# Two-layer hybrid decoder: pool up-projections moved in front of the Strassen pairs, gate sums finished in place, two sets of weight blocks

**Trace summary.** The page is one execution under the profiler, slowest core; times in us unless marked ns, Lnnn a source line. Parts: engine busy times, 40 slices in busy tenths (PEclk is TensorE's granted clock), DMA queues, the critical chain, the costliest instruction groups (busy, mean ns, idle before and its releaser), DMA issues.

```text
span 1979.4 us, 32127 instructions
## 1 busy us (share of the span) xinstructions
PE 1866.6 (94%) x12727; PEld 1755.6 (89%) x12727; DVE 1114.2 (56%) x1696; ACT 595.2 (30%) x1055; POOL 910.4 (46%) x839
## 2 busy tenths in 40 slices
PE   6999999999999899999989999999999989999995
PEld 5898989898798899999989979989888989998995
DVE  4354666664177435875454546666623773389417
ACT  6223444543123111211262335444511331111102
POOL 3242443342137777844354333343412586777334
PEclk9999999999999999999999999999999999999997
DMA  5213221054714124462141141122474132344522
GB/s 217 97 48 128 73 66 63 27 182 146 275 31 152 38 97 155 140 204 96 33 156 54 45 169 50 40 67 67 162 251 155 52 119 86 117 163 154 162 67 89
DMA packets 110800, 222.32 MB, mean 112 GB/s; under 512 B 13782, under 2 KB 37638, under 8 KB 109996
## 3 DMA queue, kind: packets, MB, share of 16 engines
q1 hardware_dynamic: 74496, 137.54, 21.3%
q10 hardware_dynamic: 36156, 82.74, 11.8%
HBM read 169.22 MB, written 51.48 MB: 111 GB/s over the span
## 4 chain that ended last, share of the span: by engine, by line
PE 64%; DVE 16%; ACT 6%; POOL 5%; issue 5%; DMA 2%; ACTq 1%; DVEq 0%; SPq 0%; POOLq 0%; PEld 0%
PE PS L710 30%; PE PS L740 9%; PE PS L851 5%; PE PS L779 4%; PE PS L688 4%; DVE MX L1892 3%; POOL WL L568 3%; PE PS L836 2%; DVE PTL L1880 2%; POOL WH L566 2%; ACT PB L1401 2%; PE PS L801 2%; ACT PTH L1194 1%; PE PS L871 1%; PE PS L812 1%
## 5 line engine op out<-in xcount | busy, mean ns | idle before, releaser
L566 POOL CAST WH<-RAW 128x512 fp32r<-128x512 f32 (+2 forms) x224 | 177.6, 793 | 617.7 <-DMA RAW<-in_wstream 617.5
L568 POOL TENSOR_TENSOR WL<-RAW,WH 128x512 fp32r<-128x512 f32 (+2 forms) x224 | 292.1, 1304 | 18.1
L622 POOL TENSOR_SCALAR PB<-PB,RC 128x128 f32<-128x128 f32 (+7 forms) x128 | 95.7, 748 | 306.9 <-DVE RC L1874 306.9
L1401 ACT ACTIVATE PB<-PS,NB 128x128 f32<-128x128 f32 (+7 forms) x128 | 94.9, 742 | 158.5 <-DVE NB L1893 158.3
L779 PE MATMUL PS<-XH,WH 128*128 128x344 f32 x384 | 126.3, 329 | 2.4 <-DVE QRAW L1845 1.4
L779 PE MATMUL PS<-XL,WH 128*128 128x344 f32 x384 | 122.6, 319 | 0.0
L779 PE MATMUL PS<-XH,WL 128*128 128x344 f32 x384 | 122.6, 319 | 0.0
L568 POOL TENSOR_TENSOR WL<-BLK,WH 128x512 fp32r<-128x512 f32 x80 | 115.3, 1441 | 6.4
L710 PE MATMUL PS<-XH,WH 128*128 128x344 f32 x528 | 116.2, 328 | 1.9 <-ACT SGB L1443 1.2
L710 PE MATMUL PS<-XL,WH 128*128 128x344 f32 x528 | 113.2, 323 | 0.0
L710 PE MATMUL PS<-XH,WL 128*128 128x344 f32 x528 | 113.1, 323 | 0.0
(11 more groups left out here) (339 smaller groups left out, 5192.6 us busy)
## 6 DMA issues: line engine op xcount, KB each, us to landing
RAW<-in_wstream SPq DMA_DIRECT2D x172, 256.0 KB, 2.7
PAGES<-in_pages SPq DMA_DIRECT2D x128, 320.0 KB, 5.0
BLK<-in_wstream SPq DMA_DIRECT2D x64, 256.0 KB, 3.9
spill_p<-PST ACTq DMA_DIRECT2D x16, 516.0 KB, 2.8
spill_g<-FST ACTq DMA_DIRECT2D x48, 172.0 KB, 1.9
MR<-spill_g ACTq DMA_DIRECT2D x16, 516.0 KB, 4.7
spill_s<-PART ACTq DMA_DIRECT2D x32, 258.0 KB, 2.1
PRJ<-spill_p ACTq DMA_DIRECT2D x16, 516.0 KB, 3.9
```

The costliest lines, as they stand in the source:

```text
L566: pool.tensor_copy(WH[:, slot, 0:size], src).then_inc(cast_done, 1)
L568: pool.tensor_tensor(WL[:, slot, 0:size], src, f(WH[:, slot, 0:size]), ALU.subtract).then_inc(w_split[slot], 1)
L622: pool.tensor_scalar(PB[:, n % 2, 0:keys], PB[:, n % 2, 0:keys], RC[:, n:n + 1], 1.0, ALU.mult, ALU.mult).then_inc(nm_done, 1)
L1401: nc.scalar.activation(PB[:, n % 2, 0:keys], score_banks(n)[:, 0:keys], ACT.Exp, bias=NB[:, n:n + 1], scale=SCALE, accum_out=SUM[:, n:n + ...
```

**Timings so far.**

| what | value |
|---|---|
| median of 3 runs | 1985.89 us (1983.63 to 1988.93) |
| profiled execution, its own time | 1981.3 us |
| its span in the trace | 1979.4 us |
| PE busy (matmuls) | 1866.6 us, 94% |
| VectorE (DVE) busy | 1114.2 us, 56% |
| GpSimd (POOL) busy | 910.4 us, 46% |
| ScalarE (ACT) busy | 595.2 us, 30% |
| share of the chain that ended last | PE 64%, DVE 16%, ACT 6%, POOL 5%, issue 5%, DMA 2% |

**Reference program.**

```python
u = x @ w_in                                     # split into pv, pg, c_q, c_kv, k_r, ag, mg_pool, mg_attn
b_pool = pool_branch(pv, pg) @ pool_up           # 512 -> 1024   ("pup" in the kernel)
b_attn = (attention(...) * silu(ag)) @ attn_up   # 512 -> 1024   ("aup")
sub = (sigmoid(mg_pool) * b_pool + sigmoid(mg_attn) * b_attn) @ w_out          # ("mgp", "mga", "out")
r = DN_ALPHA * x + sub + sigmoid(x @ ple_gate) * (p_i @ ple_proj)              # ("gate", "proj")
x = layer_norm(r, ln_g, ln_b)
```

**Change tried.** The 8 `pup` units move from behind the duos to a place between the first four and the last four `aup` units; ScalarE writes their results to DRAM (SPILL_U). The input parts of these units (PMH, PML) are now made at once behind each pool product. The sigmoid of an `mgp` duo is no longer stored: VectorE multiplies it by the reloaded `pup` row and adds it into MR at once (`rest`, for d < 4). The split of MR for `out` (MH, ML) is spread over ScalarE, GpSimd and VectorE around the last three duos, and ML takes MR's place. The weight blocks have two sets, used in turn and loaded two duos ahead. The seven products of a duo have another order and other PSUM targets. The rows that `out` is added to are kept in a tensor of their own (RR).

```diff
+UP_ORDER = ([("aup", m) for m in range(KD // 2)] + [("pup", m) for m in range(KD)]
+            + [("aup", m) for m in range(KD // 2, KD)])
...
-FROM = (0, 5, 3, 4, 1, 0, 2)
-SUMS_FOR = (0, 2, 0, 1, 3, 4, 0)
-TARGET = (3, 0, 3, 1, 2, 0, 2)
+GATES = DUOS // 2
+FROM = (0, 4, 3, 5, 1, 0, 2)
+SUMS_FOR = (0, 1, 0, 2, 3, 4, 0)
+TARGET = (3, 1, 3, 0, 2, 0, 2)
...
-        BLK, BSUM = at("BLK", 32 * ROW, [P, 4, PIECE * P]), at("BSUM", 12 * ROW, [P, 2, PIECE * P])
+        BLK = [at(f"BLK{n}", j * ROW, [P, 4, PIECE * P]) for n, j in enumerate((32, 18))]
...
-                for to, off, last_read in ((3, AT[name][n] + 4 * P, 5), (1, AT[name][n + 1], 4), (0, AT[name][n], 5),
-                                           (2, AT[name][n + 1] + 4 * P, 6)):
-                    if d > 0:
-                        slot, q = piece_of(l, B_S + d - 1, last_read)
-                        sp.wait_ge(w_split[slot], q + 1)
-                    sp.dma_start(BLK[:, to, :], wstream[bass.ds(l, 1), :, bass.ds(off, 4 * P)].rearrange("a p c -> (a p) c")
-                                 ).then_inc(x_in[to], 16)
+                if d >= 2:
+                    for o in (4, 5, 6):
+                        split_done(sp, l, B_S + d - 2, o)
+                for to, off in ((0, AT[name][n]), (1, AT[name][n + 1]), (2, AT[name][n + 1] + 4 * P), (3, AT[name][n] + 4 * P)):
+                    sp.dma_start(BLK[d % 2][:, to, :], wstream[bass.ds(l, 1), :, bass.ds(off, 4 * P)].rearrange("a p c -> (a p) c")
+                                 ).then_inc(x_in[d % 2], 16)
...
                 for d in range(DUOS):
                     for o in range(7):
-                        operand(l, d, o)
-                        if d == 0 and o == 0:
-                            low_combination(l, 4)
-                for s in range(B_P, NS):
+                        operand_low(l, d, o)
+                        if d == 0 and o == 1:
+                            low_combination(l, 3)
+                        if d in (DUOS - 3, DUOS - 2) and o == 6:
+                            low_rows(l, d - DUOS + 3)
+                low_rows(l, 2)
+                split(l, B_J, only=0)
+                low_rows(l, 3)
+                split(l, B_J, only=1)
+                for s in range(B_J + 1, NS):
                     split(l, s)
...
-                for m in range(KD):
-                    unit(l, B_A + m, rows(OGH), rows(OGL))
+                for u, (name, m) in enumerate(UP_ORDER):
+                    if u == KD // 2:
+                        pe.wait_ge(h_done, 4 * l + 4)
+                    high, low = (OGH, OGL) if name == "aup" else (PMH, PML)
+                    unit(l, B_A + u, rows(high), rows(low))
                 for d in range(DUOS):
                     duo(l, d)
                 pe.wait_ge(given, 5 * DUOS * (l + 1) - 1)
-                for m in range(KD):
-                    if m == 1:
-                        pe.wait_ge(given, 5 * DUOS * (l + 1))
-                    unit(l, B_P + m, rows(PMH), rows(PML), ready=(ph_ready, 4 * l) if m == 0 else None)
...
+                def up_spill(m):
+
+                    s, b = slab_of("pup", m), m % 2
+                    products(act, l, s)
...
+                    copy(thirds(PUST[:, b, :]), bank_set(par_of(s))).then_inc(unit_free[par_of(s)], 1)
+                    act.wait_ge(unit_free[par_of(s)], q_of(l, s) + 2)
+                    act.dma_start(SPILL_U[m], PUST[:, b, :]).then_inc(up_out[b], 16)
...
                 def rest(d, n):
 
-                    g, p, j = DUOS * l + d, d - DUOS // 2, d % (DUOS // 2)
-                    if p < 0:
+                    g, j = DUOS * l + d, d % GATES
+                    part, b, where = ((0, 0, LEFT), (3, 1, RIGHT), (2, 0, RIGHT), (1, 1, LEFT))[n]
+                    row, k = PART[:, d % 2, part, :], 2 * j + b
+                    dve.wait_ge(taken, 5 * g + n + 2)
+                    dve.wait_ge(prj_in[b], 160 * l + 16 * (d + 1 + min(max(d - GATES + 1, 0), 2)))
+                    own(v.tensor_tensor(row, row, PRJ[:, b, where], ALU.mult))
+                    if d < GATES:
+                        v.tensor_tensor(MR[:, k, where], MR[:, k, where], row, ALU.add).then_inc(i_done, 1)
                         return
...
+                for m in range(4, KD):
+                    dve.wait_ge(mh_done, KD * l + m + 1)
+                    v.tensor_tensor(ML[:, m, :], MR[:, m, :], f(MH[:, m, :]), ALU.subtract).then_inc(ml_tail, 1)
+                rest(DUOS - 1, 2)
                 rest(DUOS - 1, 3)
                 own.end()
 
-                own = steps(KD)
-
-                def low_rows(m):
-
-                    dve.wait_ge(mh_done, KD * l + m + 1)
-                    v.tensor_tensor(ML[:, m, :], MR[:, m, :], f(MH[:, m, :]), ALU.subtract).then_inc(ml_done, 1)
-
-                for m in range(KD):
-                    par, row = par_of(B_P + m), SGL[:, m % 2, :]
-                    dve.wait_ge(gate_in[m % 2], 128 * l + 64 + 16 * (m // 2) + 16)
-                    products(dve, l, B_P + m)
-                    own(v.tensor_tensor(thirds(row), bank_set(par), thirds(row), ALU.mult))
-                    dve.sem_inc(unit_free[par], 1)
-                    v.tensor_tensor(MR[:, m, :], MR[:, m, :], row, ALU.add).then_inc(m_done, 1)
-                    if m >= 1:
-                        low_rows(m - 1)
-                low_rows(KD - 1)
-                own.end()
```

More of the change, by code:

```diff
@@ L71 @@
          + [(n, g, *(((KD, 2) if n == "pg" else (1, 1))), 1) for n, g in POOL_ORDER]
-         + [("aup", m, 4, 1, 1) for m in range(KD)]
+         + [(n, m, 4, 1, 1) for n, m in UP_ORDER]
          + [(n, m, 4 * 7, 7, 0) for n in ("mgp", "gate") for m in range(0, KD, 2)]
-         + [("pup", m, 4, 1, 1) for m in range(KD)]
          + [("out", m, KD, 2, 1) for m in range(KD)])
@@ L293, in build @@
         xt_done, h_ready, hx_ready, xl_ready = sem("xt_done"), sem("h_ready"), sem("hx_ready"), sem("xl_ready")
[L295 to L299, removed]
+        shift_done, shift_ready, sb_done, sqm_ready, qa_done, ck_done, xc_ready = (
+            sem(n) for n in ("shift_done", "shift_ready", "sb_done", "sqm_ready", "qa_done", "ck_done", "xc_ready"))
+        moment_done, dv_ready, d2_ready, vr_ready, root_ready, z_ready = (
+            sem(n) for n in ("moment_done", "dv_ready", "d2_ready", "vr_ready", "root_ready", "z_ready"))
         ss_done, rt_ready, cn_ready, ch_ready, cl_ready = (sem(n) for n in ("ss_done", "rt_ready", "cn_ready",
@@ L341, in build @@
         own_v = sem("own_v")
[L342 to L345, removed]
+        cast_done, block_high, block_sums, taken, given = (
+            sem(n) for n in ("cast_done", "block_high", "block_sums", "taken", "given"))
+        rows_out, up_out = [sem("rows_out0"), sem("rows_out1")], [sem("up_out0"), sem("up_out1")]
+        xq_out, r_in, t_done = sem("xq_out"), sem("r_in"), sem("t_done")
         spare, pool_done, sg_ready = sem("spare"), sem("pool_done"), sem("sg_ready")
@@ L530, in _ @@
                     slab(l, s)
[L531 to L535, removed]
+                for b in range(2):
+                    sp.wait_ge(up_out[b], 64 * (l + 1))
+                for d in range(DUOS):
                     blocks(l, d)
-                for s in range(B_P, NS):
+                for s in range(B_J, NS):
                     slab(l, s)
-            sp.wait_ge(i_done, 4 * (DUOS // 2) * DEPTH)
+            sp.wait_ge(i_done, 4 * DUOS * DEPTH)
             sp.dma_start(GB[:], lng[DEPTH:DEPTH + 1, :].to_broadcast([P, D_MODEL])).then_inc(const_in, 16)
@@ L577, in split, with operand_low @@
                     pool.sem_inc(spare, 1)
-                    halved(slot, size, RAW[:, slot, 0:size])
-            def operand(l, d, o):
+                    casts[0] += 1
+                    pool.tensor_copy(WH[:, slot, 0:size], RAW[:, slot, 0:size]).then_inc(cast_done, 1)
+                    pool.wait_ge(cast_done, casts[0])
+                    pool.tensor_tensor(WL[:, slot, 0:size], RAW[:, slot, 0:size], f(WH[:, slot, 0:size]),
+                                       ALU.subtract).then_inc(w_split[slot], 1)
+            def operand_low(l, d, o):
+                slot, q = piece_of(l, B_S + d, o)
                 g = DUOS * l + d
-                slot, q = piece_of(l, B_S + d, o)
                 if SUMS_FOR[o]:
@@ L650, in _ @@
                             pool.tensor_tensor(OGL[:, n, :], OT[:, n, :], f(OGH[:, n, :]), ALU.subtract).then_inc(og_done, 1)
-                for m in range(KD):
-                    split(l, B_A + m)
-                    if m >= 5:
-                        low_combination(l, m - 4)
+                for u in range(2 * KD):
+                    split(l, B_A + u)
+                    if u == 8:
+                        low_combination(l, 1)
+                    if u == 12:
+                        low_combination(l, 4)
+                low_combination(l, 2)
                 for d in range(DUOS):
                     for o in range(7):
```

(177 more changed lines are left out.)

239 lines of the change are left out of this document (92 added, 147 removed).

**Effect.** Run time went up by 1.8%.

The change made the kernel slower: 2020.97 us median (2015.76 to 2022.09) against 1984.76 us for the kernel before in the same runs, a ratio of 1.0178 (95% interval 1.0163 to 1.0193). Forecast was 1964 us, with a range of 1947 to 1979.

The account below looks back on a forecast made before the run. The changed stage was taken as bound by TensorE with holes: 15.1 us per layer won, less 3 us in the gate duos and 1 us before the output product, net about 11, 22 for two layers: 1964 us (1947 to 1979).

Parts of the forecast that it names:

- The up-projections lose their holes: Around the attention up-projections and behind the duos: TensorE idle times of 5.0 us and 2.2 us per layer should go.
- The holes of the gate duos: Gate duos: 7.9 us lost per layer to GpSimd's casts and block reload should go, with 3 us lost again.
- One us before the output product: Before the output product: 1 us lost per layer, as its input split now sits at the end of the duos.
- The stated way to the other side: All 16 duos bound by slowed GpSimd casts, 22 us instead of 20.3: 27 us lost, 1991 us; chance of slower 0.07.
- The net of 22 us: Whole changed stage, both layers: about 11 us won per layer after losses, 22 us for two, giving 1964 us.

**Why the prediction was wrong.**

The main cause of the slowdown is the order of VectorE's work in a duo, a run of seven products of 24 matmuls; each layer has eight. The changed kernel put the three block sums of the next duo and a quarter of the gate sum ahead of the addition that reads the fifth product out of PSUM, and the seventh product is added up in the same PSUM banks, so it has to wait for that addition. In the second duo VectorE reached these two pieces 4.4 us before TensorE was through with the sixth product; the pieces took 5.7 us and the addition 0.7 us, so TensorE stood for 2.1 us. In the fifth to seventh duo the pieces took longer (7.4 us in the fifth). So TensorE paused for 2.1 to 4.0 us in seven of eight duos, 19.9 us in layer 0, and the matmuls there took another 11.2 us, most of them behind the pauses at the lower granted clock. With only the sums moved back behind the additions the kernel took 1967.66 us instead of 2020.97; with only the quarter moved behind the addition of the fifth product, 1964.01 us. Nothing else was changed in either, so the order made the kernel slower, and not the amount of work by itself.

Point by point:

- **The up-projections lose their holes, the times in which TensorE idles: right, and more than forecast.** Forecast was a gain of 5.0 us in front and 2.2 us behind the duos per layer; the units went from 103.6 to 91.3 us in layer 0, 12.3 us. The forecast counted idle time only and left out the matmuls that run at the lower clock after a hole (clock 0.97 before, 1.00 after).
- **The holes of the gate duos (the last four) close with the second set of weight blocks, less 3 us lost again: this is the step that failed.** The forecast compared sums of work per duo, 19.9 us for GpSimd with 20.3 us for TensorE, and found that both fit. It never looked at when, within a duo, VectorE gets to the one operation that TensorE waits for. In place of 4.9 us gained (7.9 less 3), 23.2 us were lost in layer 0. With the quarter of the gate sum behind that operation the duos took 164.3 us against 170.4 before in layer 0 and 166.1 against 169.0 in layer 1, gains of 6.1 and 2.9 us: the forecast term was about right for that order.
- **One us before the output product: too small.** It was 3.0 us in the changed kernel, and 5.4 us once the quarter was moved back. In both, 6.5 us passed from the start of ScalarE's high part of the first rows of MR, the input of the output product, to the first matmul of that product; with the pauses 3.5 us of them ran beside the duos, without them 1.1 us. In between GpSimd makes the low part of these rows and splits the first weight piece; it had finished the last duo's operands 4.9 us before and waited for ScalarE's high part, which stands in ScalarE's list behind a sigmoid and DMA issues. That another order there would take the pause off was not tried. Timeline of ScalarE and then of GpSimd with the quarter moved back:

```profile
865.89 2.10 ACTq L1616 DMA_DIRECT2D RR<-spill_r  x2
868.10 2.02 ACT L1213 ACTIVATE MH<-MR 128x1032 fp32r<-128x1032 f32 x2 [1.61 <-issue]
```

```profile
863.04 1.31 POOL L591 TENSOR_TENSOR WL<-BLK,WH 128x512 fp32r<-128x512 f32 x1
869.25 2.37 POOL L605 TENSOR_TENSOR ML<-MR,MH 128x1032 fp32r<-128x1032 f32 x1 [4.89 <-ACT MH L1213]
```

- **The stated way to the other side, every duo bound by the work of GpSimd and VectorE at some 22 us, 1991 us in all: right in its direction, 30 us short, and wrong in its mechanism.** With the same work in another order the duos ran at 20.5 us in layer 0 and 20.8 us in layer 1. The slowing that it starts from is there: a multiply of 516 columns took 1.79 us beside GpSimd's work and 0.70 us with GpSimd idle, first VectorE and then GpSimd:

```profile
746.75 1.79 DVE L2141 TENSOR_TENSOR PART<-PART,PRJ 128x516 f32<-128x516 f32 x1
...
750.87 0.70 DVE L2141 TENSOR_TENSOR PART<-PART,PRJ 128x516 f32<-128x516 f32 x1
```

```profile
746.37 1.62 POOL L591 TENSOR_TENSOR WL<-BSUM,WH 128x512 fp32r<-128x512 f32 x1
...
749.09 1.60 POOL L591 TENSOR_TENSOR WL<-BLK,WH 128x512 fp32r<-128x512 f32 x1
755.05 0.61 POOL L589 CAST WH<-BSUM 128x512 fp32r<-128x512 f32 x1 [4.36 <-issue]
```

The Trainium skill says of VectorE and GpSimd that their shared port pair is an exclusive lock and not a split of bandwidth (Trainium Architecture — The Big Picture, "What this means for kernel authors"); the 1.79 us agree with that. The slowing helped to make the list in front of the addition too long: at 0.7 us each, an estimate from the row with GpSimd idle, the five operations of the two pieces in each of the first four duos would take 3.5 us and the addition 0.7 us, within the 4.4 us there were. No run took the slowing off by itself.

- **The net of 22 us came out with the one operation in its place, in part by luck.** With the quarter moved back the kernel is 1964.01 us, 1.1% faster than before (ratio 0.9890, 0.9873 to 0.9906), but the terms differ from the forecast: in layer 0 the units won 12.3 us and the duos 6.1, and the pause before the output product cost 5.4, where 7.2, 4.9 and 1 were forecast.

One term the forecast did not have: outside the changed stage the profiled execution is some 5 us longer. Most of it is a lower granted clock in 16 us ahead of the first up-projection of layer 1, 0.57 instead of 0.89, about 5 us of work by the estimate 16 x 0.32. The three variants with VectorE's list in another order show it too (0.57 to 0.59), so the order in the duos is not its cause; the cause was not found. The pause before the output product is still in every faster variant.

**What to carry to other kernels.**

Before adding up what each engine does in a period, list for each engine the operations that another engine waits for, and count the work that stands in front of each of them in program order against the time until it is needed: here 6.4 us, the addition itself included, against 4.4. Reads of an accumulator that a later matmul reuses belong early in their engine's list, but not so early that the engine idles for them: with the addition of the fifth product ahead of both pieces, VectorE idled for that product, the stall moved to the third product of a later duo, and the kernel took 1970.67 us. When a change shifts work between stages, re-check the order inside the stage that receives it.

**What was not expected of the hardware.**

A pause of TensorE can cost more than its length: behind pauses of 2.1 to 4.0 us a pair of duo matmuls took 0.43 us instead of 0.24 for some 3.5 us (granted clock 0.53 in one such stretch, about the lower level, 1.2 of 2.4 GHz), and 19.9 us of pauses went with a loss of 31.1 us. With pauses of at most 1.5 us left, the duos' clock stayed at 1.00. The length of a pause does not decide it alone: with the addition of the fifth product first, pauses of 2.75 and 3.56 us in layer 0 left the clock at 1.00, and one of 4.30 us in layer 1 was followed by 0.50. Nor does the trace show a pause wherever the clock is low: in the 16 us at 0.57 ahead of layer 1's first up-projection TensorE has no idle time. What decides it, no run here shows.

The Trainium skill says that TensorE's array clock is gated to 1.2 GHz when the array is idle (Advanced Engine Details and Errata, "Clock Domains"); the low stretches behind the pauses agree, while the pauses that left the clock at 1.00 and the low stretch without idle time do not follow from that sentence.
